# MLP ring loaded behind the last input slabs, w_out's late rows in two loads, residual as identity products, last norm by halves

### What does this kernel compute?

```python
def reference(x, ...):            # x: (1, 1024, 1024) float32, one layer
    h = rmsnorm(x, norm1_w)
    proj = h @ w_in
    o_a = gated_deltanet(...)      # 4 heads of 128, chunks of 64
    o_b = multiscale_pool(...)     # 4 groups of 128, windows 2/4/8/16
    x = x + jnp.concatenate([o_a, o_b], axis=-1) @ w_out
    h = rmsnorm(x, norm2_w)
    up = causal_dwconv(h @ w_up, ffn_conv_w) + ffn_conv_b   # width 3, 2 x 2816 columns
    gate, val = jnp.split(up, 2, axis=-1)
    x = x + (jax.nn.silu(gate) * val) @ w_down
    return rmsnorm(x, final_norm_w)
```

### What does the change do?

- The first five slots of the ring (MLP steps 0 to 4) are issued right behind slabs 13 to 17 (z1 to p2), after the last split slab's matmuls, where before all 22 steps were issued behind the late load of w_out.
- w_out's late rows come as two loads: m 5 and 6 (1,024 KB) after the third head's outputs, m 7 (512 KB) after `m_mm`.
- The residual is no longer transposed to a PSUM pair, copied out by ScalarE and added by VectorE at the end. Eight products with the identity start the two accumulation banks of the MLP's down projection with it.
- The last norm: each half (bank) is signalled as it is finished, squared by ScalarE straight from PSUM, and multiplied by the norm's weights on VectorE; the first half's mean square goes into the logarithm as its bias; the scale is then put on half 0 by VectorE and on half 1 by ScalarE.

```diff
--- before.py
+++ after.py
@@ -258,7 +258,7 @@
         pool_bias = sb("pool_bias", [P, PG])
         bias_q = sb("bias_q", [P, 1])
         eps_b = sb("eps_b", [P, 1])
-        stats = sb("stats", [P, 4])
+        stats = sb("stats", [P, 5])
 
 
         x2 = x_win
@@ -270,7 +270,6 @@
         act_lo = rwin_lo[:, :].rearrange("p (s t) -> p s t", s=2)
         up_c = raw[:, 0, 0:6 * P].rearrange("p (s e t) -> p s e t", s=3, e=2)
         act_t = raw[:, 1, 0:3 * P].rearrange("p (s t) -> p s t", s=3)
-        res = k_spare
         y_sb = m_k
         y_sq = v_tok[1]
         norm_row = inv_rhs[:, :, :].rearrange("p j t -> p (j t)")
@@ -286,7 +285,7 @@
         up_in = [sem(f"up_in{s}") for s in range(RING)]
         down_in = [sem(f"down_in{s}") for s in range(RING)]
         names = """cols_in ba_w_in par_in pos_in pool_w_in wo_in norm_row_in out_written
-            wo_late_in x_win_in iota_done ident_done cmp_done ge_done mask_done consts_done eps_done
+            wo_late_in wo_last_in x_win_in iota_done ident_done cmp_done ge_done mask_done consts_done eps_done
             x_hi x_lo sq_x ssum_step ssum_mm ln_x rstd_done xwn_done
             ba_w_zero ba_w_done parts_done ba_mm ba_evac ba_T_mm ba_done sc_act sc_dve g_split cum_mm ex_done
             slab_hi_done slab_lo_done dense_done dense_evac conv_k conv_q conv_v silu_done sq_done
@@ -296,9 +295,10 @@
             qk_mm aqk_lead aqk_done qg_done x0T_mm y0_evac s_mm t1_evac xt_mm rhs_done lhs_done own_set own_done beta_tabs beta_m_done y_mm y_upd
             m_mm m_evac_act m_evac_dve ks_mm right_made s_upd_mm s_upd o_mm o_evac
             osq_done osum_mm oln o_r on_done cat_heads pool_step pool_done lin_mm cat_pool
-            out_mm x2_done sq2_done ssum2_mm ln2 rstd2_done live2 h2_done resT_mm res_done
-            up_mm tap0 tap_step gate_silu act_done act_hi_done act_lo_done down_hi_done down_lo_done down_mm y_done y_sq_done y_ln y_r y_out""".split()
+            out_mm x2_done sq2_done ssum2_mm ln2 rstd2_done live2 h2_done 
+            up_mm tap0 tap_step gate_silu act_done act_hi_done act_lo_done down_hi_done down_lo_done down_mm y_sum_mm y_w_done y_half_done y_ln y_r""".split()
         S = {n: sem(n) for n in names}
+        y_out = [sem(f"y_out{n}") for n in range(2)]
 
         block = ctx.enter_context(nc.Block())
 
@@ -392,6 +392,15 @@
                 elif n >= 2:
                     sp.wait_ge(S["dense_done"], last_use(n - 2))
                 sp.dma_start(stage[:, n % 2, :], w_in[n]).then_inc(stage_in[n % 2], 16)
+
+            def ffn(g):
+
+                if g >= RING:
+                    sp.wait_ge(S["up_mm"], 2 * (g - RING + 1))
+                sp.dma_start(ring_up(g).rearrange("p e k n -> p (e k n)"), w_up[g]).then_inc(up_in[g % RING], 16)
+                if g >= RING:
+                    sp.wait_ge(S["down_lo_done"], g - RING + 1)
+                sp.dma_start(ring_down(g), w_down[g]).then_inc(down_in[g % RING], 16)
 
             for k in range(KT):
                 if k < 2:
@@ -412,29 +421,26 @@
                     sp.wait_ge(S["xwn_done"], 1)
                     sp.dma_start(wo[:, 0:WO_EARLY, :, :], w_out[:, 0:WO_EARLY, :, :]).then_inc(S["wo_in"], 16)
                 slab(n)
-
-            def ffn(g):
-
-                if g >= RING:
-                    sp.wait_ge(S["up_mm"], 2 * (g - RING + 1))
-                sp.dma_start(ring_up(g).rearrange("p e k n -> p (e k n)"), w_up[g]).then_inc(up_in[g % RING], 16)
-                if g >= RING:
-                    sp.wait_ge(S["down_lo_done"], g - RING + 1)
-                sp.dma_start(ring_down(g), w_down[g]).then_inc(down_in[g % RING], 16)
+                if n >= FIRST_FFN_BEHIND and n - FIRST_FFN_BEHIND < RING:
+
+                    sp.wait_ge(S["dense_done"], last_use(SPLIT_SLABS[-1]))
+                    ffn(n - FIRST_FFN_BEHIND)
 
 
             sp.wait_ge(S["dense_done"], NG)
             sp.dma_start(x_win[:, :, :], x_cols[:, :, W0:SEQ]).then_inc(S["x_win_in"], 16)
             sp.wait_ge(S["o_mm"], HEADS - 1)
+            sp.dma_start(wo[:, WO_EARLY:KT - 1, :, :], w_out[:, WO_EARLY:KT - 1, :, :]).then_inc(S["wo_late_in"], 16)
+
             sp.wait_ge(S["m_mm"], 3 * HEADS)
-            sp.dma_start(wo[:, WO_EARLY:KT, :, :], w_out[:, WO_EARLY:KT, :, :]).then_inc(S["wo_late_in"], 16)
+            sp.dma_start(wo[:, KT - 1:KT, :, :], w_out[:, KT - 1:KT, :, :]).then_inc(S["wo_last_in"], 16)
 
             sp.dma_start(norm_row, final_norm_w.to_broadcast([P, D])).then_inc(S["norm_row_in"], 16)
 
-            for g in range(FT):
+            for g in range(RING, FT):
                 ffn(g)
             for n in range(2):
-                sp.wait_ge(S["y_out"], n + 1)
+                sp.wait_ge(y_out[n], 1)
                 sp.dma_start(out[:, n * BANK:(n + 1) * BANK], y_sb[:, n * BANK:(n + 1) * BANK])\
                   .then_inc(S["out_written"], 16)
             sp.wait_ge(S["out_written"], 32)
@@ -808,8 +814,6 @@
             act.wait_ge(S["ln2"], 1)
             act.activation(rstd2[:, :], rstd2[:, :], ACT.Exp, scale=-0.5).then_inc(S["rstd2_done"], 1)
             act.preload_act_table(ACT.Silu)
-            act.wait_ge(S["resT_mm"], 1)
-            act.activation(res[:, :], bank(4, 2), ACT.Copy).then_inc(S["res_done"], 1)
 
             def make_down_hi(g):
                 act.wait_ge(down_in[g % RING], 16 * (g // RING + 1))
@@ -842,13 +846,19 @@
                     make_down_hi(g + 1)
             act.preload_act_table_set(LN_EXP_SET)
             for n in range(2):
-                act.wait_ge(S["y_done"], n + 1)
-                act.activation(y_sq[:, n * BANK:(n + 1) * BANK], y_sb[:, n * BANK:(n + 1) * BANK], ACT.Square,
-                               accum_out=stats[:, n:n + 1]).then_inc(S["y_sq_done"], 1)
+                act.wait_ge(S["y_sum_mm"], n + 1)
+                act.activation(y_sq[:, n * BANK:(n + 1) * BANK], bank(4 + n), ACT.Square,
+                               accum_out=stats[:, n:n + 1]).then_inc(S["y_half_done"], 1)
+            act.wait_ge(S["y_half_done"], 2)
             act.wait_ge(S["y_ln"], 1)
-            act.activation(stats[:, 3:4], stats[:, 2:3], ACT.Ln, scale=1.0 / D, bias=eps_b[:, :]).then_inc(S["y_ln"], 1)
+            act.activation(stats[:, 3:4], stats[:, 1:2], ACT.Ln, scale=1.0 / D, bias=stats[:, 2:3])\
+                .then_inc(S["y_ln"], 1)
             act.wait_ge(S["y_ln"], 2)
-            act.activation(stats[:, 2:3], stats[:, 3:4], ACT.Exp, scale=-0.5).then_inc(S["y_r"], 1)
+            act.activation(stats[:, 4:5], stats[:, 3:4], ACT.Exp, scale=-0.5).then_inc(S["y_r"], 1)
+            act.wait_ge(S["y_r"], 1)
+            act.wait_ge(S["y_w_done"], 2)
+            act.activation(y_sb[:, BANK:2 * BANK], y_sb[:, BANK:2 * BANK], ACT.Copy, scale=stats[:, 4:5])\
+                .then_inc(y_out[1], 1)
 
 
         @block.vector
@@ -1227,19 +1237,18 @@
                 dve.wait_ge(S["act_hi_done"], g + 1)
                 dve.tensor_tensor(act_lo[:, g % 2, :], act_t[:, g % 3, :], act_hi[:, g % 2, :].bitcast(F32), ALU.subtract)\
                    .then_inc(S["act_lo_done"], 1)
-            dve.wait_ge(S["down_mm"], FT)
-            dve.wait_ge(S["res_done"], 1)
-            for n in range(2):
-                c = slice(n * BANK, (n + 1) * BANK)
-                dve.tensor_tensor(y_sb[:, c], res[:, c], bank(4 + n), ALU.add).then_inc(S["y_done"], 1)
-            dve.wait_ge(S["y_sq_done"], 2)
-            dve.tensor_tensor(stats[:, 2:3], stats[:, 0:1], stats[:, 1:2], ALU.add).then_inc(S["y_ln"], 1)
-            dve.wait_ge(S["y_r"], 1)
             dve.wait_ge(S["norm_row_in"], 16)
             for n in range(2):
                 c = slice(n * BANK, (n + 1) * BANK)
-                dve.scalar_tensor_tensor(y_sb[:, c], y_sb[:, c], stats[:, 2:3], norm_row[:, c], ALU.mult, ALU.mult)\
-                   .then_inc(S["y_out"], 1)
+                dve.wait_ge(S["y_half_done"], n + 1)
+                if n == 0:
+                    dve.tensor_scalar(stats[:, 2:3], stats[:, 0:1], 1.0 / D, EPS, ALU.mult, ALU.add)\
+                       .then_inc(S["y_ln"], 1)
+                dve.tensor_tensor(y_sb[:, c], bank(4 + n), norm_row[:, c], ALU.mult).then_inc(S["y_w_done"], 1)
+            dve.wait_ge(S["y_w_done"], 1)
+            dve.wait_ge(S["y_r"], 1)
+            dve.tensor_scalar(y_sb[:, 0:BANK], y_sb[:, 0:BANK], stats[:, 4:5], None, ALU.mult)\
+               .then_inc(y_out[0], 1)
 
 
         @block.tensor
@@ -1461,7 +1470,7 @@
 
             def out_part(m, ks):
                 if m >= WO_EARLY:
-                    pe.wait_ge(S["wo_late_in"], 16)
+                    pe.wait_ge(S["wo_last_in" if m == KT - 1 else "wo_late_in"], 16)
                 b = [lo <= m < hi for lo, hi in OUT_BANKS].index(True)
                 first = OUT_BANKS[b][0]
                 for k in ks:
@@ -1626,20 +1635,24 @@
             last.then_inc(S["ssum2_mm"], 1)
 
             for m in range(KT):
```

(21 more changed lines are left out.)

### Where does the old version spend its time?

One profiled execution on the slowest core, in us unless ns is written; L12 is line 12 of the kernel. 1 busy time (PEld: TensorE's weight loads), 2 busy tenths in 40 slices (PEclk: granted clock), 3 DMA queues, 4 the chain that ended last, 5 costly groups with the idle time before them and its releaser, 6 DMA issues.

```text
span 448.7 us, 6788 instructions; the slowest of 8 cores (423.4 to 448.7 us)
## 1 busy us (share of the span) xinstructions
PE 402.3 (90%) x2562; PEld 356.9 (80%) x2562; DVE 267.2 (60%) x582; ACT 178.1 (40%) x309; POOL 145.3 (32%) x154
## 2 busy tenths in 40 slices
PE   0889997999889979999799997989799999999993
PEld 0548686878678868887799896979799999999991
DVE  5998997758859568667765546531443333434343
ACT  1863473174321725205442132310544434444543
POOL 7022645804437044500310051000063333554450
PEclk9999998999999989999978888888888888999998
DMA  7922001009100130000123021089968877999401
GB/s 205 304 96 84 12 1 47 1 12 294 70 1 0 38 102 2 2 1 0 48 69 115 13 90 47 0 219 315 349 223 256 286 272 250 310 314 329 161 2 47
DMA packets 13024, 55.99 MB, mean 125 GB/s; under 512 B 1728, under 2 KB 3008, under 8 KB 9920
## 3 DMA queue, kind: packets, MB, share of 16 engines
q1 hardware_dynamic: 12704, 55.40, 37.8%
q10 hardware_dynamic: 288, 0.16, 0.2%
HBM read 55.03 MB, written 0.52 MB: 124 GB/s over the span
## 4 chain that ended last, share of the span: by engine, by line
PE 65%; DVE 19%; issue 6%; ACT 5%; DMA 4%; SPq 0%; DVEq 0%
PE ps L1655 19%; PE ps L1352 15%; PE ps L1562 4%; PE ps L1297 3%; PE ps L1571 3%; PE ps L1468 3%; DVE kv L377 3%; DMA big<-in_xT 2%; PE ps L1255 2%; PE ps L1257 2%; PE ps L1256 2%; DVE rstd_row L910 2%; DVE inv_lhs L1072 2%; DMA big<-in_w_out 2%; DVE inv L1154 2%
## 5 line engine op out<-in xcount | busy, mean ns | idle before, releaser
L1655 PEld LDWEIGHTS ps<-kv,ring 128*128 128x128 f32 x704 | 89.1, 204 | 2.4 <-issue 0.7
L1655 PE MATMUL ps<-kv,ring 128*128 128x130 f32 x704 | 89.3, 289 | 0.4 <-DVE kv L1207 0.4
L588 POOL TENSOR_TENSOR slab_lo<-ring,slab_hi 128x1024 fp32r<-128x1024 f32 x22 | 51.9, 2360 | 111.2 <-ACT slab_hi L822 111.2
L1220 DVE SCALAR_TENSOR_TENSOR raw<-ps,cols,raw 128x128 f32<-128x128 f32 x88 | 30.9, 351 | 63.2 <-ACT raw L832 61.6
L742 ACT ACTIVATE t<-ps 128x256 f32<-128x256 f32 x48 | 18.5, 385 | 81.5 <-PE ps L1562 81.2
L1352 PE MATMUL ps<-xw_hi,slab_hi 128*128 128x512 f32 (+1 forms) x120 | 48.9, 407 | 0.0
L1352 PE MATMUL ps<-xw_lo,slab_hi 128*128 128x512 f32 (+1 forms) x120 | 47.6, 397 | 0.0
L1352 PE MATMUL ps<-xw_hi,slab_lo 128*128 128x512 f32 (+1 forms) x120 | 47.4, 395 | 0.0
L479 POOL TENSOR_TENSOR slab_lo<-stage,slab_hi 128x256 fp32r<-128x256 f32 x24 | 17.6, 766 | 63.3 <-ACT slab_hi L604 63.3
L832 ACT ACTIVATE raw<-ps,cols 128x128 f32<-128x128 f32 x44 | 20.1, 457 | 43.3 <-PE ps L1655 43.3
L1562 PE MATMUL ps<-inv_rhs,lmat 128*128 128x128 f32 x192 | 31.3, 293 | 4.1 <-DVE m_k L1174 1.8
(11 more groups left out here) (297 smaller groups left out, 792.4 us busy)
## 6 DMA issues: line engine op xcount, KB each, us to landing
ring<-in_w_up SPq DMA_DIRECT2D x22, 1024.0 KB, 7.4
ring<-in_w_down SPq DMA_DIRECT2D x22, 512.0 KB, 8.6
stage<-in_w_in SPq DMA_DIRECT2D x20, 512.0 KB, 3.9
big<-in_xT SPq DMA_DIRECT2D x8, 512.0 KB, 12.4
big<-in_w_out SPq DMA_DIRECT2D x1, 2560.0 KB, 14.0
big<-in_w_out SPq DMA_DIRECT2D x1, 1536.0 KB, 8.7
xwn<-in_xT SPq DMA_DIRECT2D x1, 520.0 KB, 5.1
inv_rhs<-in_final_norm_w SPq DMA_DIRECT2D x1, 512.0 KB, 11.2
```

Of the source, the lines that this page charges most:

```text
L588: pool_.tensor_tensor(down_lo[:, g % 2, :], ring_down(g), down_hi[:, g % 2, :].bitcast(F32), ALU.subtract)\
L1220: dve.scalar_tensor_tensor(y, bank(up_bank(g, e))[:, LEAD - tap:WIN - tap], cols[:, c + LEAD - tap:c + LEAD - tap + 1], y, ALU.mult, ALU.add)\
L1655: last = pe.matmul(bank(up_bank(g, e))[:, 0:WIN], ring_up(g)[:, e, k, :], h2[:, k, :], start=(k == 0), stop=(k == KT - 1))
```

### How fast was the old version?

| | us |
|---|---|
| median of 3 runs (lowest to highest) | 450.47 (450.17 to 454.96) |
| the profiled execution's own time | 450.76 |
| span of its slowest core, core 2 | 448.7 |
| spans of the other cores | 423.4 to 447.7 |
| TensorE busy on core 2 | 402.3 (90%) |
| VectorE, ScalarE, GpSimd busy on core 2 | 267.2, 178.1, 145.3 |

### What was expected?

TensorE was taken to bound the kernel through the MLP. From 450.5 us, 1.1 for w_out's wait and 1.8 for the end gave 447.6; 0.4 for a shorter low clock gave 447.2 us, range 441.0 to 450.5.

### Did it help?

New time over old: 0.987, so faster.

| | before | after |
|---|---|---|
| median, first series (4 runs each) | 451.38 us (450.17 to 454.96) | 444.52 us (443.96 to 446.36) |
| ratio, 95% interval | | 0.987 [0.9833, 0.9907] |
| second series, executions with no core held low | 435.39 us (435.33 to 435.45, 4) | 430.06 us (429.31 to 430.08, 3) |
| ratio, 95% interval | | 0.9869 [0.9841, 0.9898] |
| TensorE busy, slowest core of the first profile | 402.3 us | 398.6 us |

The account below looks back on a forecast made before the run.

Parts of the forecast that it names:

- the faster class: Whole kernel: the outcome that the change makes it faster by over 1%, given a chance of 0.32.
- TensorE bounds the MLP and no load holds it, so earlier slots win nothing: MLP: TensorE is busy 20.00 of every 20 us, so filling five ring slots some 60 us earlier wins nothing itself.
- The wait for w_out goes: 1.1 us: Late load of w_out: TensorE's wait for it on core 2, the slowest, should vanish, winning 1.1 us.
- A shorter low clock after that wait: 0.4 us: After the wait for w_out: a shorter stretch at a low clock, worth 0.4 us.
- The end: 1.8 us: After the last matmul: 0.7 us for the addition, 0.5 for the first square, 0.6 for the last multiplication, 1.8 us won.
- The residual's products cost nothing: Wait for the second norm: the residual's products replace transposes and ScalarE loses a copy nobody waited for, 0 us.
- The way to the other side: Slabs 14 to 18: queued behind 1,536 KB each, 1.5 us wait for five gives about 455 us; slower by over 1% 0.07.
- The clock as the other uncertainty: Core 2 runs at 0.81 until 380 us; 20 us more or less of low clock are 4 us of time.
- the cores start the MLP closer together, and this does it: MLP: all eight cores start within 2 us, draw current together and are held at 0.81; 444 us expected, no chance given.
- The theory that the early ring slots moved the low stretches and so made the gain: Ring's place moved the 0.81 stretches, helping the slowest core; slots put back would give 447 to 449 us; no chance given.

### Why was the prediction right, and where one of its terms was too small?

The main cause of the gain is w_out's late rows coming as two loads. With that and the early ring, but the old end, the kernel took 431.65 us where the kernel before took 435.4: 3.7 us. The second cause is the shorter end, which took it on to 430.06 us: 1.6 us. Together they are the 1.3% that was measured (0.9869, interval 0.9841 to 0.9898, with no core held at a low clock; 0.987 in the first measurement, 451.38 to 444.52 us). The ring's early slots gave nothing: with them put back the kernel took 428.67 us beside 435.3, and alone they left it at 434.67 and 434.96 us. On the chip of these two runs the gain without the early slots (6.6 us) and that of the whole change with zeros in the MLP (6.9 us) came out 1 to 1.5 us larger than on the other chip (5.3 us); what makes that difference is not shown. Nor did any run have w_out in two loads without another part of the change, or tell the earlier issue of rows 5 and 6 from the smaller size of the last load.

The prediction's 447.2 us was 3.3 us below the kernel before, and it gave 0.61 to a change within 1%; the gain was nearly twice that, and the faster class, with 0.32, came. The measured 444.52 us lies inside the stated range, but a low clock on all eight cores, which nobody had forecast, had its part in that number.

Point by point:

- *TensorE bounds the MLP and no load holds it, so earlier slots win nothing.* Right. In the profile before, TensorE was busy 20.00 of every 20 us there, at either clock, and no wait for a slot was among its waits; the kernel with only this part done and the one with only this part undone say the same.
- *The wait for w_out goes: 1.1 us.* Right in kind, too small in size: 3.7 us. This is the step that missed. The 1.1 us was read on core 2, the slowest of that one execution, and core 2 was slowest because its clock was at 0.81 from about 221 to 380 us. Among the cores without that stretch, those that end last are those that wait longest (2.6 us on core 6, 2.2 us on core 5 and 3.7 us on core 0 in the profile before, against 0 to 0.9 us on cores 1, 4 and 7; 2.3 to 3.3 us on the three slowest cores with only the ring moved). What sets the wait is how long the load takes from issue to landing: 6.2 us on core 1 (no wait) to 10.3 us on core 0, for the same 1,536 KB; why it differs by core is not shown. The low clock took about 1.1 us off it: cores 5 and 2 had the same 8.7 us, and waited 2.2 and 1.1 us. The lines of cores 0, 5 and 2, load and wait:

```profile
big<-in_w_out SPq DMA_DIRECT2D x1, 1536.0 KB, 10.3
PE ps L1468 <- DMA big<-in_w_out: 3.7, 1, 3.7
...
big<-in_w_out SPq DMA_DIRECT2D x1, 1536.0 KB, 8.7
PE ps L1468 <- DMA big<-in_w_out: 2.2, 1, 2.2
...
big<-in_w_out SPq DMA_DIRECT2D x1, 1536.0 KB, 8.7
PE ps L1468 <- DMA big<-in_w_out: 1.1, 1, 1.1
```

- *A shorter low clock after that wait: 0.4 us.* Too small as well, and no row stood behind it: core 2 kept its 0.81 after its wait. After a wait of 3.7 us core 0 of the kernel before worked at 0.50, which is 1.2 GHz. These are two of its windows, with the clock third from the right:

```profile
292.00:294.00 2.00, 0.73 (x3) 0.73 (x4) 0.00 (x0) 0.00 (x0) 0.00 (x0) 0.69 0.99 373
294.00:296.00 2.00, 2.00 (x11) 2.00 (x10) 0.16 (x1) 0.00 (x0) 0.00 (x0) 0.50 0.99 381
```

  TensorE worked for 0.73 us of the first window, and the next window behind these has 0.96. If the clock was at half in those 0.73 us (an estimate), the lost work is 0.36 + 1.00 + 0.08 = 1.4 us. That TensorE's clock gate falls to half rate when it has been idle is what the Trainium skill states ("TensorE: Matmul & The Clock Gate", Part 1); the trace agrees, with 0.50 right behind the idle 3.7 us. So the wait was paid twice there, 3.7 + 1.4 us, and with w_out in two loads no core shows 0.50 between 290 and 300 us. Not every wait is: core 5's 2.2 us left the clock at 1.00, and of a wait of 2.5 us for VectorE that ends between 220 and 225 us on every core, core 6 came out at 0.50 and core 1 at 1.00.
- *The end: 1.8 us.* Right: 1.6 us between the runs, and 7.2 us from the last product to the end before, 5.5 us after. Up to the last result of VectorE and ScalarE it is 4.7 and 2.7 us, so 2.0 us are won on the engines; the stores of the two halves, which now leave together, take 0.3 us of them back. The three parts are seen one by one: the addition of the residual (half of 1.28 us) no longer stands ahead of a square, the first square runs beside TensorE's last products, and behind the exponential stand 0.48 us on VectorE beside 0.72 us on ScalarE instead of 1.41 us on VectorE alone.
- *The residual's products cost nothing.* Nearly: the eight products show as sixteen matmuls (1.95 us) where eight transposes took 1.03 us. In the changed kernel the MLP's first product starts 0.64 us after VectorE's first h2, instead of 0.50 us: 0.14 us lost.
- *The way to the other side: waits for slabs behind 1,536 KB each, 1.5 us for five slabs.* The mechanism is there, its size is smaller: up to 3.1 us per core in total (with the old end), 2.2 us on the slowest core in the changed kernel's second profile (430.08 us, no core held). That core's clock then stood at 0.50 from 240 to 242 us, so this wait too was paid twice. With the slots late again no such wait is left on any core, and the MLP starts at 305.1 to 310.8 us on the eight cores, against 308.0 to 312.1 us with them early.
- *The clock as the other uncertainty.* Right to be in the range. In the first measurement it decided both absolute times: core 2 at 0.81 for 160 us before, all eight cores at 0.81 through most of the MLP after. There the MLP began 12.2 us earlier and took 6.6 us longer. That this pair has nearly the same ratio as the one at a level clock (0.987 and 0.9869) is partly chance.

One thing stays open: why all eight cores were held at 0.81 in the MLP in the first four executions of the changed kernel (mean clocks 0.94 to 0.96) and in none of the later four. The rival "the cores start the MLP closer together, and this does it" was tried by the unaltered kernel: it began the MLP within 4.1 us, against 1.9 us, and ran at 1.00. That leaves a narrow form of it untested, and a difference of the chip or its state. The theory that the early ring slots moved the low stretches and so made the gain fell, since the gain is there without them and with zeros in the MLP (428.82 against 435.75 us).

### What carries over to other kernels?

Read the price of a wait on the cores that would end last at a level clock, not only on the core that happened to be slowest in one execution, and add what the clock loses after it: here 1.1 us read became 3.7 us won. A load's time to landing can differ by core (6.2 to 10.3 us for the same bytes here), and so does the wait for it. Loads placed earlier are worth nothing if no engine waits for them, and they delay whatever stands behind them in the same queue (waits for slabs of up to 3.1 us here). With one late load split by when its destinations come free (1,024 KB early, 512 KB late) the whole wait was gone, and no engine had more to compute.

### What did the runs show of the hardware?

- A core pair can be held at 0.81 while its neighbours run at 1.00: cores 2 and 3 of the profile before ended at 448.7 and 447.7 us, cores 0 and 1 beside them at 431.4 and 423.4 us. In other executions it was cores 0 and 1, 4 and 5, or 6 and 7, mostly at mean clocks of 0.91 to 0.93, and in some all four cores of a die: 0.85 to 0.90 on cores 0 to 3 in the changed kernel's 470.04 us.

```profile
core 0: 431.4 us, clock 0.990
core 1: 423.4 us, clock 0.997
core 2: 448.7 us, clock 0.920
core 3: 447.7 us, clock 0.914
```

  A limit of 13/16 of the clock on a die with three or more cores in dense matmuls is what the Trainium skill states ("TensorE: Matmul & The Clock Gate", "Seeing it yourself"). The 0.81 agrees with it. That it takes the whole die does not agree with these rows, where it took two of four cores, and in the changed kernel's second profile all eight cores went through the MLP at 1.00; here the measurement decides.
- At 0.81 an MLP step took 5.85 us and at 1.00 it took 4.96 us on core 2 of the kernel before (its products start at 350.41 and 356.26, and at 394.62 and 399.58 us, in the chain of work that ended last).
- Zeros in the MLP neither removed the held pairs (four of seven executions of the kernel before with zeros had cores 6 and 7 at mean clocks of about 0.92, 451.90 to 454.84 us) nor changed an undisturbed time (435.75 against 435.3 us). In the profile before, the held stretch begins at about 221 us, ahead of the MLP.

```profile
220.00:222.00 2.00, 0.80 (x6) 0.53 (x4) 1.93 (x5) 1.10 (x3) 1.42 (x2) 0.90 0.37 141
...
228.00:230.00 2.00, 2.00 (x16) 2.00 (x16) 1.61 (x2) 1.29 (x3) 0.00 (x0) 0.81 0.56 221
```
